# Moving part of a depthwise convolution to GpSimd: 44 taps in two operations each

## The chip, the cores and the metric

The kernel runs on one core of one Trainium2 chip. Its time is the device time of one execution in microseconds, as a median of runs: 2524.02 us before the change (three runs, 2523.73 to 2525.37). The engines are called PE (TensorE, matmul), DVE (VectorE), ACT (ScalarE), POOL (GpSimd) and SP (SyncE, here a queue of loads).

## The reference, cut to what matters

The kernel computes two transformer blocks of two layers each, over 512 tokens of width 1024, in float32. The change touches only the beginning of the first layer, a gated depthwise convolution over time:

```python
def conformer_conv(u, b_glu, w_dw, b_dw, ln_g, ln_b):
    u = u + b_glu
    a, gate = jnp.split(u, 2, axis=-1)
    v = a * jax.nn.sigmoid(gate)
    v = causal_dwconv(v, w_dw, b_dw)      # 31 taps, each channel by itself
    v = layernorm(v, ln_g, ln_b)
    return jax.nn.silu(v)
```

It has 768 channels and 31 taps: the output of a channel at time t is the sum over `back` from 0 to 30 of a weight times the value at t - back. Beside it the layer has a memory attention (four heads over 256 memory rows). Both results, side by side, go through an output projection.

## The kernel before, in words

Channels lie on partitions and time along the columns, so the 768 channels are six tiles of 128 x 512, `conv_v[:, j]` before and `conv_y[:, j]` behind the convolution. A tap of tile j is a shift by `back` columns, a multiplication by one weight per partition and an addition.

All work of the engines is written out by hand in one order per engine; each engine runs its own list, with semaphores between the lists. Weights come in strips of 256 columns: SP loads a strip, ACT writes its high part (`split_high`, L379) and DVE its low part (`split_low`, L410, an instruction that reads two SBUF tensors of 2048 columns). PE multiplies a tile of a strip in three passes of eight matmuls (high by high, low by high, high by low; L444). A strip has two tiles, so six passes.

The stage `Opening` holds the change. Its six GLU strips give the six channel tiles: when PE is through a strip s, ACT forms the sigmoid (L980) and DVE takes the product into `conv_v` (`vector_take`, L987), which frees PE's banks. Then follow a strip for the memory's queries and two for its keys and values. The 31 taps of a tile are shared out:

- PE forms the first 11 taps of tiles 2 to 5 (`taps`, L2203), as matmuls with a diagonal matrix of weights that ACT makes (L2184). Each is two records in the trace. They stand between the passes of the strips, as steps of a generator: two taps, then a pass, and in the sixth step one tap. When a tile's eleven are summed, ACT copies them with the bias to `conv_y` (`begin`, L2213) and signals `conv_begun`. Tiles 0 and 1 are begun by ACT with one tap (L2216).
- DVE adds the other taps, one instruction each (L2228, a multiplication and an addition in place on `conv_y`, which reads `conv_v` and `conv_y`). `ROUNDS` in `Conv` says in which order the tiles' taps go; a round holds one tap of one tile or of two, and a drain ends it. `ROUNDS` in `Opening` says how many rounds follow the taking of each strip; the last ones stand in slots of the memory attention (`vector_between`, `vector_slot`).

DVE's order in a strip s is: take tile s, low part of strip s + 2, then rounds. So a round that is late makes the next take late. PE's taps of tile j wait for the take of tile j (`glu_done`), its third pass of a strip for the low part, and ACT's sigmoid for the take before the last.

When all taps of a tile are in (`convolved`), ACT squares it and PE sums it up for the layer norm, in slots of the memory attention. POOL makes constants at the start, issues small loads, waits until the raw tokens are turned, and then issues the loads of the modulation weights (`modulation.load`, L2046), of which the first two have free slots and the others wait for DVE.

Of the kernel before, what the change touches and what calls it, by code (L numbers as in the profile page):

```python
# [12 lines left out]
ALU = mybir.AluOpType  # L13
AX = mybir.AxisListType

P = 128
D = 1024
KD = D // P
SEQ = 512
# [4 lines left out]
NCONV = CONV // P  # L24
TAPS = 31
# [30 lines left out]
def build(nc, a, out):  # L56
    ctx = ExitStack()
    with ctx:
# [22 lines left out]
        acc = sb("acc", [P, SEQ])  # L81
        accq = sb("accq", [P, SEQ])
# [83 lines left out]
        with ExitStack() as main:  # L166
            conv_v = sb("conv_v", [P, NCONV, SEQ], F32, main)
            sb("conv_end", [P, 2, SEQ], F32, main)
            conv_y = sb("conv_y", [P, NCONV, SEQ], F32, main)
            sb("norm_end", [P, 2, SEQ], F32, main)  # L170
            q_mem0 = sb("q_mem0", [P, 2, SEQ], F32, main)
            diag = sb("diag", [P, 8, P], F32, main)
# [96 lines left out]
        diag_made, taps_summed = Signal("diag_made", "act"), Signal("taps_summed", "pe")  # L269
        mod_rowed, mod_taken = Signal("mod_rowed", "act"), Signal("mod_taken", "act")  # L270
        conv_begun, convolved = Signal("conv_begun", "act"), Signal("convolved", "dve")
        angles_in, tables_made = Signal("angles_in", "dve"), Signal("tables_made", "act")
        squares, roots, highs = Signal("squares", "act"), Signal("roots", "act"), Signal("highs", "act")
        swapped, gates = Signal("swapped", "act"), Signal("gates", "act")
# [753 lines left out]
        class TakeFF(Take):  # L1028
# [15 lines left out]
            def weight(self, tap, s, f):  # L1044
                return col("w_dw_f", self.conv * 3 * 2 * FT + tap * 2 * FT + f * FT + self.first + s)
# [1103 lines left out]
        class Conv:  # L2149

            BY_PE = range(2, NCONV)
            PE_TAPS = 11
            SHARES = (range(0, 8), range(8, PE_TAPS))
            ROUNDS = [((0,), 12), ((0, 1), 18), ((1, 2), 12), ((2, 3), 8), ((3,), 4), ((3, 4), 8), ((4,), 4), ((4, 5), 8), ((5,), 12)]

            def __init__(self):
                self.begun0, self.done0 = conv_begun.reserve(NCONV), convolved.reserve(NCONV)
                self.made0, self.summed0 = diag_made.reserve(2 * len(self.BY_PE)), taps_summed.reserve(2 * len(self.BY_PE))
                left = [TAPS - (self.PE_TAPS if j in self.BY_PE else 1) for j in range(NCONV)]
                self.plan, self.ended = [], []  # L2160
                for tiles, count in self.ROUNDS:
                    for _ in range(count):
                        self.plan.append([(j, TAPS - left[j]) for j in tiles])
                        for j in tiles:
                            left[j] -= 1
                            if not left[j]:
                                self.ended.append(j)
                assert not any(left) and self.ended == sorted(self.ended)

            def weight(self, j, back):  # L2170
                return col("w_dw_a", (TAPS - 1 - back) * NCONV + j)

            def diagonal(self, n):
                return diag[:, n, :] if n < 8 else acc[:, (n - 8) * P:(n - 7) * P]

            def bank(self, j):
                return 7 - (j - self.BY_PE[0]) % 2
# [7 lines left out]
                last.then_inc(diag_made.sem, 1)  # L2185

            def first_diagonals(self, act, part):
                for n in ((0, 1, 2, 3), (4, 5, 6, 7), (8, 9, 10))[part]:
                    last = act.activation(self.diagonal(n), ident[:, :], ACT.Copy, scale=self.weight(self.BY_PE[0], n))
                if part:  # L2190
                    last.then_inc(diag_made.sem, 1)

            def taps(self, pe, mem_turn, glu):
                yield
                pe.wait_ge(lows.sem, mem_turn.low0 + KD // 2)
                for i, j in enumerate(self.BY_PE):
                    pe.wait_ge(glu_done.sem, glu.glu0 + j + 1)
                    if i >= 2:
                        pe.wait_ge(conv_begun.sem, self.begun0 + j - 1)
                    for share, taps in enumerate(self.SHARES):  # L2200
                        pe.wait_ge(diag_made.sem, self.made0 + 2 * i + share + 1)
                        for n in taps:
                            last = pe.matmul(ps[:, self.bank(j), n:SEQ], self.diagonal(n), conv_v[:, j, 0:SEQ - n],  # L2203
                                             start=(n == 0), stop=(n == self.PE_TAPS - 1))
                            if n == taps[-1]:
                                last.then_inc(taps_summed.sem, 1)
                            if n % 2 or n == self.PE_TAPS - 1:
                                yield

            def begin(self, act, j, glu):  # L2210
# [8 lines left out]
            def rounds(self, dve):  # L2219
                begun = 0  # L2220
                for round in self.plan:
                    if round[-1][0] >= begun:
                        begun = round[-1][0] + 1
                        dve.wait_ge(conv_begun.sem, self.begun0 + begun)
                    ended = 0
                    for j, back in round:
                        to = conv_y[:, j, back:SEQ]
                        dve.scalar_tensor_tensor(to, conv_v[:, j, 0:SEQ - back], self.weight(j, back), to, ALU.mult, ALU.add)  # L2228
                        ended += back == TAPS - 1
                    if ended:  # L2230
                        dve.drain().then_inc(convolved.sem, ended)
                    else:
                        dve.drain()  # L2233
                    yield
# [116 lines left out]

        class Opening(Stage):

            ROUNDS = {0: 12, 1: 1, 2: 9, 3: 12, 4: 12, 5: 7, 6: 9, "turn": 1}
            MEM_ROUNDS, BETWEEN_ROUNDS, SLOT_ROUNDS = (4, 0), (1, 1, 1, 1, 1, 1, 1, 1), (1, 1, 2, 1, 1, 1, 1, 1)
            UP, SQUARED = {0: 0, 2: 1, 4: 2, 5: 3, 6: 4, 8: 5}, {1: 0, 3: 1, 5: 2, 6: 3, 7: 4, 9: 5}
            MEANS = 9

# [229 lines left out]
        class Choose:  # L2588

            ROUNDS = TOPK // 8  # L2590

# [355 lines left out]
        opening = Opening(glu, q_run, mem_runs)  # L2947
# [198 lines left out]
        for name, v in vectors:  # L3146
            r0, n = row_of[name], v.shape[0]
# [27 lines left out]
        @block.gpsimd  # L3175
        def _(pool):
            start_signals(pool, "pool")
            pool.memset(eps_rms, RMS_EPS)
            pool.memset(eps_ln, LN_EPS)
            pool.drain().then_inc(eps_in, 1)  # L3180
            pool.memset(ident[:, :], 0.0)
            pool.memset(ones[:, :], 1.0)
            pool.memset(mean_of[:, :], 1.0 / D)
            pool.memset(causal[:, :], 0.0)
            pool.memset(before[:, :], 0.0)
            pool.memset(neg_tri[:, :], -1.0)
            pool.memset(neg_ones[:, :], -1.0)
            pool.memset(vec_rows[:, VT - 1, :], 0.0)
            pool.drain()
            pool.affine_select(out=ident[:, :], in_=ident[:, :], compare_op=ALU.not_equal, fill=1.0, base=0,  # L3190
                               pattern=[[-1, P]], channel_multiplier=1)
            pool.affine_select(out=causal[:, :], in_=causal[:, :], compare_op=ALU.is_ge, fill=MASKED, base=0,
                               pattern=[[-1, P]], channel_multiplier=1)
            pool.affine_select(out=before[:, :], in_=before[:, :], compare_op=ALU.is_ge, fill=MASKED, base=-1,
                               pattern=[[1, P]], channel_multiplier=-1)
            pool.affine_select(out=neg_tri[:, :], in_=neg_tri[:, :], compare_op=ALU.is_ge, fill=0.0, base=0,
                               pattern=[[-1, P]], channel_multiplier=1)
            pool.drain().then_inc(constants_in, 1)
            for to, src in vector_loads:
                pool.dma_start(to, src).then_inc(vectors_in, 16)  # L3200
            pool.dma_start(rope_const, a["rope_const"]).then_inc(tables_in, 16)
            pool.dma_start(gate_bias[0:FOX, :], a["b_f"].rearrange("(h o) -> h o", o=1)).then_inc(tables_in, 16)
            pool.dma_start(cosT[:, :].bitcast(I32), a["positions_2"][0].partition_broadcast(P)).then_inc(tables_in, 16)
            for n, name in enumerate(("lam_q1_2", "lam_k1_2", "lam_q2_2", "lam_k2_2")):
                pool.dma_start(lams[:, n, :], a[name][0].partition_broadcast(P)).then_inc(tables_in, 16)
            pool.wait_ge(turned_heads.sem, opening.raw_turn.turned)
            modulation.load(pool, 0, MOD_PARTS // 2)
            rows.load(pool)
            pool.wait_ge(value_in.sem, fox_mixed.value0 + len(fox_mixed.units))
            pool.wait_ge(max_in.sem, fox_mixed.max0 + 2 * len(fox_mixed.units))  # L3210
            modulation.load(pool, MOD_PARTS // 2, MOD_PARTS // 2)
            output.load(pool, dif_mixed)
# [60 lines left out]
```

## Time and profile before

| | |
|---|---|
| median of three runs | 2524.02 us |
| profiled execution, its own time | 2526.29 us |
| its span, first to last instruction | 2524.2 us |
| opening up to the memory attention | 0 to about 155.7 us |
| memory attention, with the last rounds | about 155.7 to 190.3 us |
| POOL busy, whole span | 76.5 us in 154 instructions |
| granted TensorE clock, mean | 0.998 |

In the profile, a line such as L2228 is a line of the kernel. A row of a timeline merges instructions of one line in a row; it gives the start, the duration from the first start to the last end, the engine, the output and the inputs. Behind it in brackets stands the idle time of the engine before it and what ended that. Busy time of PE is modelled, and its instructions overlap, so the cost of a matmul is read from the starts of what follows.

### The profile page before, as it was taken

To read this page: it belongs to the slowest core of one execution; us is meant where nothing else is said; L and a number is where in the kernel's file an instruction comes from. 1 tells how busy PE (TensorE), PEld (TensorE's weight loads), DVE (VectorE), ACT (ScalarE), POOL (GpSimd) and SP (SyncE) were. 2 spreads that over 40 slices of the span, in tenths; PEclk is the share of its full clock that TensorE was granted. 3 is DMA by queue.
4 is the path that set the end of the run, shared out by engine and by line. 5 is a ranking of instruction groups with operands and counts; after the bars stand their busy time and mean duration, and the time that the engine had idled before them with its cause. 6 is when DMAs were issued, how large, how long until landed. Compare 5 with 4: busy or idle time off the path is not lost.

```text
span 2524.2 us, 30984 instructions
## 1 busy us (share of the span) xinstructions
PE 2487.3 (99%) x12337; PEld 1953.1 (77%) x12337; DVE 1533.2 (61%) x2300; ACT 1053.4 (42%) x1630; POOL 76.5 (3%) x154
## 2 busy tenths in 40 slices
PE   8999999999999999999999999999999999999999
PEld 7667877778777887777777578888878778888887
DVE  6996788777555497868667654333266676433334
ACT  6345333334555342423554744122246674422223
POOL 2000000000000001000000000000000000000000
PEclk9999999999999999999999999999999999999999
DMA  6123366452321346545232023333322213333321
GB/s 180 51 84 100 111 190 191 147 187 84 101 68 55 113 151 201 174 154 158 80 100 68 1 67 100 100 88 96 88 79 75 60 51 86 100 95 89 100 79 56
DMA packets 328127, 262.45 MB, mean 104 GB/s; under 512 B 13690, under 2 KB 312894, under 8 KB 327984
## 3 DMA queue, kind: packets, MB, share of 16 engines
q1 hardware_dynamic: 312288, 206.13, 27.7%
q0 software_dynamic: 15696, 54.34, 6.7%
q8 instruction: 98, 1.61, 0.3%
q14 instruction: 45, 0.37, 0.1%
HBM read 258.32 MB, written 2.12 MB: 103 GB/s over the span
## 4 chain that ended last, share of the span: by engine, by line
PE 88%; DVE 5%; ACT 3%; DVEq 3%; issue 1%; ACTq 0%; DMA 0%; PEldq 0%; PEld 0%
PE ps L444 59%; PE ps L484 7%; PE ps L476 6%; PE ps L480 6%; PE ps L1561 2%; DVE conv_y L2228 2%; PE ps L1601 2%; PE ps L1575 1%; DVEq L2233 1%; PE ps L2739 1%; DVE wL L410 1%; DVEq L1093 0%; DVE tmpA L1103 0%; PE ps L1161 0%; PE ps L2728 0%
## 5 line engine op out<-in xcount | busy, mean ns | idle before, releaser
L410 DVE TENSOR_TENSOR wL<-raw,wH 128x2048 fp32r<-128x2048 f32 (+1 forms) x183 | 410.8, 2245 | 119.3 <-ACT wH L379 113.4
L379 ACT ACTIVATE wH<-raw 128x2048 fp32r<-128x2048 f32 (+1 forms) x183 | 341.9, 1870 | 224.1 <-PE ps L444 89.5
L444 PE MATMUL ps<-hH,wH 128*128 128x512 f32 x1656 | 427.6, 400 | 0.3 <-ACT tmpA L767 0.3
L444 PE MATMUL ps<-hH,wL 128*128 128x512 f32 x1656 | 425.3, 399 | 0.0
L444 PE MATMUL ps<-hL,wH 128*128 128x512 f32 x1656 | 425.2, 399 | 0.0
L444 PEld LDWEIGHTS ps<-hH,wH 128*128 128x128 f32 x1656 | 307.8, 188 | 83.9 <-issue 11.8
L444 PEld LDWEIGHTS ps<-hH,wL 128*128 128x128 f32 x1656 | 309.1, 188 | 80.7 <-issue 8.6
L444 PEld LDWEIGHTS ps<-hL,wH 128*128 128x128 f32 x1656 | 309.2, 188 | 79.5 <-issue 7.2
L1129 DVE TENSOR_TENSOR tmpB<-ps,tmpB 128x512 f32<-128x512 f32 x44 | 30.4, 691 | 228.2 <-PE ps L444 228.2
L1066 ACT ACTIVATE tmpA<-ff_up,cols 128x512 f32<-128x512 f32 x88 | 67.1, 809 | 239.5 <-DVEq L1093 239.5
L476 PE MATMUL ps<-gH,wH 128*128 128x512 f32 x456 | 148.9, 399 | 0.7 <-ACT gH L2290 0.7
L480 PE MATMUL ps<-gH,wL 128*128 128x512 f32 x456 | 147.8, 396 | 0.2 <-DVE wL L410 0.2
L484 PE MATMUL ps<-gL,wH 128*128 128x512 f32 x480 | 139.4, 396 | 0.0
L1103 DVE SCALAR_TENSOR_TENSOR tmpA<-ff_up,cols,tmpA 128x510 f32<-128x510 f32 (+1 forms) x176 | 124.3, 748 | 23.9 <-ACT tmpA L1066 17.1
L2056 DVE SCALAR_TENSOR_TENSOR mod_acc<-mod_ring,silu_c,mod_acc 128x1024 f32<-128x1024 f32 x84 | 107.7, 1282 | 44.0 <-DMA mod_ring<-w_mod 41.4
L1120 ACT ACTIVATE gH<-tmpB 128x512 fp32r<-128x512 f32 x44 | 27.8, 632 | 234.4 <-DVE tmpB L1129 234.4
L444 PE MATMUL ps<-gH,wH 128*128 128x512 f32 x480 | 122.7, 396 | 0.5 <-ACT mod L2085 0.5
L444 PE MATMUL ps<-gL,wH 128*128 128x512 f32 x480 | 122.4, 395 | 0.0
L444 PE MATMUL ps<-gH,wL 128*128 128x512 f32 x480 | 122.4, 395 | 0.0
L853 DVE SCALAR_TENSOR_TENSOR xT<-ps,mod_plus,xT 128x512 f32<-128x512 f32 x56 | 41.2, 749 | 131.5 <-PE ps L484 69.2
L444 PEld LDWEIGHTS ps<-gH,wH 128*128 128x128 f32 x480 | 89.9, 188 | 22.5 <-ACT mod L2085 1.0
L444 PEld LDWEIGHTS ps<-gL,wH 128*128 128x128 f32 x480 | 90.2, 188 | 21.8
(422 smaller groups left out, 3281.1 us busy)
## 6 DMA issues: line engine op xcount, KB each, us to landing
raw<-w_up SPq DMA_DIRECT2D x132, 512.0 KB, 5.2
mod_ring<-w_mod POOLq DMA_DIRECT2D x96, 512.0 KB, 4.3
raw<-w_down SPq DMA_DIRECT2D x32, 1024.0 KB, 5.8
raw<-w_gate SPq DMA_DIRECT2D x44, 512.0 KB, 4.0
raw<-w_down SPq DMA_DIRECT2D x16, 768.0 KB, 4.5
raw<-w_in_even SPq DMA_DIRECT2D x9, 1024.0 KB, 5.2
raw<-w_out SPq DMA_DIRECT2D x8, 1024.0 KB, 5.3
raw<-w_in_odd SPq DMA_DIRECT2D x16, 512.0 KB, 4.6
```

The source lines that it names most:

```text
L379: last = act.activation(wH[:, st.part, 0:st.size], raw[:, st.slot, 0:st.size], ACT.Copy)
L410: last = dve.tensor_tensor(wL[:, st.part, 0:st.size], raw[:, st.slot, 0:st.size], wH[:, st.part, 0:st.size].bitcast(F32), ALU.subtract)
L444: last = pe.matmul(dst, left, right, start=(t == 0 and k == 0), stop=(t == 2 and k == self.kt - 1))
L476: pe.matmul(dst, *operands(wH, srcH, k), start=(k == order[0]), stop=False)
L480: return pe.matmul(dst, *operands(wL, srcH, k), start=False, stop=False)
L484: return pe.matmul(dst, *operands(wH, srcL, k), start=False, stop=(k == order[-1]))
L1066: last = act.activation(tmpA[:, 2 * u + f, :], ff_up[:, 2 * u + f, :], ACT.Identity, bias=self.bias(s, f), scale=self.weight(2, s, f))
L1103: dve.scalar_tensor_tensor(t, ff_up[:, 2 * u + f, 0:SEQ - back], self.weight(2 - back, s, f), t, ALU.mult, ALU.add)
L1561: mm = pe.matmul(ps[:, bank + hh, 0:seen], pair.q[lo:lo + DH, qt * P:qt * P + P], pair.k[lo:lo + DH, 0:seen], start=True, stop=True)
L1601: mm = pe.matmul(self.out(n)[lo:lo + rows, qt * P:qt * P + P], pair.values(k, hh), self.turns[:, t % 2, hh, k * P:k * P + P], start=(k == ...
L2056: dve.scalar_tensor_tensor(mod_acc[:, :], mod_ring[:, u, :], silu_c[:, k:k + 1], mod_acc[:, :], ALU.mult, ALU.add).then_inc(mod_free[u], 1)
L2228: dve.scalar_tensor_tensor(to, conv_v[:, j, 0:SEQ - back], self.weight(j, back), to, ALU.mult, ALU.add)
```

## The change

POOL gets 12 taps of tile 1 and 8 each of tiles 2 to 5, 44 in all. It has no fused instruction here, so each tap is a product into one of two buffers (`acc`, `accq`) and an addition of it onto `conv_y`; the next product is issued ahead of the addition, and a drain follows each pair. POOL waits for `conv_begun` of the tile, and signals `pool_convolved` when its taps of the tile are in. DVE starts on tiles 1 to 5 only behind that signal. PE keeps the first 7 taps of its four tiles instead of 11, and DVE has 112 taps instead of 140, all in rounds of one tile. POOL's work stands ahead of its loads of the modulation weights. DVE's rounds are shared out anew: all 16 of tile 4 behind the query strip, none behind the two memory strips, and tile 5's 16, one each, in the slots of the memory attention, where 22 taps were.

```diff
             BY_PE = range(2, NCONV)
-            PE_TAPS = 11
-            SHARES = (range(0, 8), range(8, PE_TAPS))
-            ROUNDS = [((0,), 12), ((0, 1), 18), ((1, 2), 12), ((2, 3), 8), ((3,), 4), ((3, 4), 8), ((4,), 4), ((4, 5), 8), ((5,), 12)]
+            PE_TAPS = 7
+            SHARES = (range(0, 4), range(4, PE_TAPS))
+            POOL_TAPS = {1: 12, 2: 8, 3: 8, 4: 8, 5: 8}
+            ROUNDS = [((0,), 30), ((1,), 18), ((2,), 16), ((3,), 16), ((4,), 16), ((5,), 16)]
...
+            def first(self, j):
+                return self.PE_TAPS if j in self.BY_PE else 1
+
+            def pool_product(self, pool, j, back):
+                pool.tensor_scalar((acc, accq)[back % 2][:, back:SEQ], conv_v[:, j, 0:SEQ - back], self.weight(j, back), None, ALU.mult)
+
+            def pool_taps(self, pool):
+                for j, count in self.POOL_TAPS.items():
+                    pool.wait_ge(conv_begun.sem, self.begun0 + j + 1)
+                    taps = range(self.first(j), self.first(j) + count)
+                    self.pool_product(pool, j, taps[0])
+                    pool.drain()
+                    for back in taps:
+                        if back != taps[-1]:
+                            self.pool_product(pool, j, back + 1)
+                        to = conv_y[:, j, back:SEQ]
+                        pool.tensor_tensor(to, to, (acc, accq)[back % 2][:, back:SEQ], ALU.add)
+                        pool.drain()
+                    pool.drain().then_inc(pool_convolved.sem, 1)
...
-                            if n % 2 or n == self.PE_TAPS - 1:
+                            if n:
                                 yield
...
-                        dve.wait_ge(conv_begun.sem, self.begun0 + begun)
+                        if begun - 1 in self.POOL_TAPS:
+                            dve.wait_ge(pool_convolved.sem, self.pool0 + list(self.POOL_TAPS).index(begun - 1) + 1)
+                        else:
+                            dve.wait_ge(conv_begun.sem, self.begun0 + begun)
...
-            ROUNDS = {0: 12, 1: 1, 2: 9, 3: 12, 4: 12, 5: 7, 6: 9, "turn": 1}
-            MEM_ROUNDS, BETWEEN_ROUNDS, SLOT_ROUNDS = (4, 0), (1, 1, 1, 1, 1, 1, 1, 1), (1, 1, 2, 1, 1, 1, 1, 1)
+            ROUNDS = {0: 12, 1: 2, 2: 11, 3: 17, 4: 16, 5: 16, 6: 16, "turn": 2}
+            MEM_ROUNDS, BETWEEN_ROUNDS, SLOT_ROUNDS = (0, 0), (1, 1, 1, 1, 1, 1, 1, 1), (1, 1, 1, 1, 1, 1, 1, 1)
...
+            opening.conv.pool_taps(pool)
             pool.wait_ge(turned_heads.sem, opening.raw_turn.turned)
             modulation.load(pool, 0, MOD_PARTS // 2)
```

## Rows read from the trace of the kernel before

**Rows 1.** The page, busy time, share of the span and instructions of each engine.

```profile
PE 2487.3 (99%) x12337; PEld 1953.1 (77%) x12337; DVE 1533.2 (61%) x2300; ACT 1053.4 (42%) x1630; POOL 76.5 (3%) x154
```

**Rows 2.** Stretches: from:to, length, busy by engine, clock, DMA share, GB/s.

```profile
core 0: us, PE busy (x) PEld busy (x) DVE busy (x) ACT busy (x) POOL busy (x), PEclk, DMA share, GB/s
64.50:155.70 91.20, 89.79 (x363) 60.73 (x362) 86.16 (x110) 29.22 (x52) 0.00 (x0) 1.00 0.21 70
```

**Rows 3.** Waits of PE from 30 to 190.3 us, longest first.

```profile
PE ps L1575 <- DVE mem_probs L1706: 1.4, 1, 1.4
```

**Rows 4.** Timeline of DVE, 0 to 400 us: start, duration, instructions.

```profile
40.56 9.76 DVE L2228 SCALAR_TENSOR_TENSOR conv_y<-conv_v,cols,conv_y 128x511 f32<-128x511 f32 x12
...
67.63 13.04 DVE L2228 SCALAR_TENSOR_TENSOR conv_y<-conv_v,cols,conv_y 128x495 f32<-128x495 f32 x18
80.85 0.75 DVE L987 SCALAR_TENSOR_TENSOR conv_v<-ps,cols,tmpA 128x512 f32<-128x512 f32 x1 [0.19 <-issue]
...
101.47 0.75 DVE L987 SCALAR_TENSOR_TENSOR conv_v<-ps,cols,tmpA 128x512 f32<-128x512 f32 x1 [0.18 <-issue]
...
153.46 2.29 DVE L410 TENSOR_TENSOR wL<-raw,wH 128x2048 fp32r<-128x2048 f32 x1
...
285.86 0.75 DVE L2054 TENSOR_SCALAR mod_acc<-mod_ring,silu_c 128x1024 f32<-128x1024 f32 x1
```

**Rows 5.** Timeline of PE, 0 to 400 us, taps of tile 2 and the first of 3.

```profile
69.08 1.87 PE L2203 MATMUL ps<-conv_v,diag 128*128 128x510 f32 x4
...
72.65 1.87 PE L2203 MATMUL ps<-conv_v,diag 128*128 128x508 f32 x4
...
83.33 1.01 PE L2203 MATMUL ps<-conv_v,acc 128*128 128x502 f32 x2
...
86.04 1.88 PE L2203 MATMUL ps<-conv_v,diag 128*128 128x512 f32 x4
```

**Rows 6.** Tile conv_y, DVE's taps: shortest, median and longest in ns.

```profile
L2228 DVE SCALAR_TENSOR_TENSOR conv_y<-conv_v,cols,conv_y x140: 710/729/751, 40.6 to 186.9; 128x501 f32<-128x501 f32 x6, 128x500 f32<-128x500 f32 x6, 128x499 f32<-128x499 f32 x6, 128x498 f32<-128x498 f32 x6
```

**Rows 7.** Groups of POOL by form: busy us, mean ns, idle before.

```profile
L2842 POOL MEMSET affine_rows<- 128x1024 f32 x1 | 1.0, 955 | 928.9 <-PE ps L1601 928.9
...
L3192 POOL TENSOR_SCALAR_AFFINE_SELECT causal<-causal 128x128 f32<-128x128 f32 x1 | 0.3, 289 | 0.0
...
L3181 POOL MEMSET ident<- 128x128 f32 x1 | 0.2, 205 | 0.2 <-issue 0.2
...
L3178 POOL MEMSET small<- 128x1 f32 x1 | 0.1, 99 | 0.8 <-POOLq L3263 0.8
```

**Rows 8.** Timeline of POOL, 0 to 400 us, around a drain and its first loads.

```profile
2.55 0.20 POOL L3188 MEMSET vec_rows<- 128x128 f32 x1
3.03 0.29 POOL L3190 TENSOR_SCALAR_AFFINE_SELECT ident<-ident 128x128 f32<-128x128 f32 x1 [0.28 <-issue]
...
50.34 0.54 POOL L2046 DMA_DIRECT2D mod_ring<-w_mod  x1 [34.66 <-PE ps L1988]
```

**Rows 9.** Timeline of ACT, 30 to 200 us, beginnings of tiles 1 and 5.

```profile
51.33 0.82 ACT L2216 ACTIVATE conv_y<-conv_v,cols 128x512 f32<-128x512 f32 x1 [2.88 <-DVEq L989]
...
144.10 0.69 ACT L2213 ACTIVATE conv_y<-ps,cols 128x512 f32<-128x512 f32 x1 [3.73 <-PE ps L2203]
```

**Rows 10.** Tile mod_ring, DVE's instructions with two and with one SBUF tensor.

```profile
L2056 DVE SCALAR_TENSOR_TENSOR mod_acc<-mod_ring,silu_c,mod_acc x84: 1275/1282/1289, 290.4 to 1167.6; 128x1024 f32<-128x1024 f32 x84
L2054 DVE TENSOR_SCALAR mod_acc<-mod_ring,silu_c x12: 745/748/756, 285.9 to 1139.4; 128x1024 f32<-128x1024 f32 x12
```

**Rows 11.** Stretches of line L2228 alone, DVE busy and clock.

```profile
52.10:64.50 12.40, 5.56 (x8) 1.00 0.53 164
64.50:155.70 91.20, 67.66 (x98) 1.00 0.21 70
```

**Rows 12.** Stretches of line L410 alone, the low parts.

```profile
52.10:64.50 12.40, 1.58 (x1) 1.00 0.53 164
64.50:155.70 91.20, 16.00 (x7) 1.00 0.21 70
```

More of the change, by code:

```diff
@@ L271, in build @@
         conv_begun, convolved = Signal("conv_begun", "act"), Signal("convolved", "dve")
+        pool_convolved = Signal("pool_convolved", "pool")
         angles_in, tables_made = Signal("angles_in", "dve"), Signal("tables_made", "act")
@@ L2151, in build @@
             BY_PE = range(2, NCONV)
-            PE_TAPS = 11
-            SHARES = (range(0, 8), range(8, PE_TAPS))
-            ROUNDS = [((0,), 12), ((0, 1), 18), ((1, 2), 12), ((2, 3), 8), ((3,), 4), ((3, 4), 8), ((4,), 4), ((4, 5), 8), ((5,), 12)]
+            PE_TAPS = 7
+            SHARES = (range(0, 4), range(4, PE_TAPS))
+            POOL_TAPS = {1: 12, 2: 8, 3: 8, 4: 8, 5: 8}
+            ROUNDS = [((0,), 30), ((1,), 18), ((2,), 16), ((3,), 16), ((4,), 16), ((5,), 16)]
             def __init__(self):
                 self.begun0, self.done0 = conv_begun.reserve(NCONV), convolved.reserve(NCONV)
+                self.pool0 = pool_convolved.reserve(len(self.POOL_TAPS))
                 self.made0, self.summed0 = diag_made.reserve(2 * len(self.BY_PE)), taps_summed.reserve(2 * len(self.BY_PE))
-                left = [TAPS - (self.PE_TAPS if j in self.BY_PE else 1) for j in range(NCONV)]
+                left = [TAPS - self.first(j) - self.POOL_TAPS.get(j, 0) for j in range(NCONV)]
                 self.plan, self.ended = [], []
@@ L2173, in diagonal @@
             def diagonal(self, n):
-                return diag[:, n, :] if n < 8 else acc[:, (n - 8) * P:(n - 7) * P]
+                return diag[:, n, :]
             def bank(self, j):
@@ L2187, in first_diagonals @@
             def first_diagonals(self, act, part):
-                for n in ((0, 1, 2, 3), (4, 5, 6, 7), (8, 9, 10))[part]:
+                for n in ((0, 1), (2, 3), (4, 5, 6))[part]:
                     last = act.activation(self.diagonal(n), ident[:, :], ACT.Copy, scale=self.weight(self.BY_PE[0], n))
```

## The prediction

> **What bounds the kernel now.** The page's busy table comes first [rows 1]: PE is busy for 99% of the span, so at first sight whatever PE loses in columns the kernel gains in time. That share is a mean over many stages, so the second view is the table of stretches for the opening, where the edit lies [rows 2]. From 64.5 to 155.7 us PE is busy for 89.79 of 91.20 us and DVE for 86.16: two engines are full side by side at a granted clock of 1.00, and POOL does nothing. The third view is the list of PE's waits from 30 us to the end of the memory attention at 190.3 us; its longest entry is 1.4 us [rows 3], so PE is the bound here as well, but with DVE close behind. The timeline of DVE shows how close [rows 4]: the taking of GLU tile 3 starts at 80.85 us and takes 0.75, and PE starts tile 3's taps, which need it, at 86.04 [rows 5]; the slack is 4.4 us. From one taking to the next (80.85 to 101.47) DVE needs 20.6 us, the pace of PE. A delay of DVE above some 4 us therefore reaches PE.
>
> **PE's part.** A step of two taps and one matmul pass of eight lasts 72.65 - 69.08 = 3.57 us, a step of one tap and one pass 86.04 - 83.33 = 2.71 [rows 5]; a tap costs 0.86 us. Four taps of each of four tiles go: 16 x 0.85 = 13.6 us less, 3.4 us in each strip of six passes (20.5 us becomes 17.1). The number of steps per tile stays six (2, 1, 1, 1, 1, 1 taps instead of 2, 2, 2, 2, 2, 1), so a tile's taps stand beside the same passes as before. ACT makes 16 diagonals fewer, off the path.
>
> **VectorE's part.** 28 taps go at 0.729 us [rows 6]: 20.4 us. Against that, all rounds are now of one tile. Twelve single taps last 9.76 us, 0.81 each, and eighteen of the paired rounds 13.04, 0.72 each [rows 4]; 32 taps were single and 112 are, so 80 x 0.085 = 6.8 us of bubbles come back. DVE by itself saves 13.6 us, as PE does.
>
> **GpSimd's part, the unknown.** It gets 44 products (one input, about 500 columns) and 44 additions (two inputs), and after each pair a drain. No row has POOL at such work. Memsets give a rate for writing alone: 955 ns at 1024 columns, 205 at 128, so 0.84 ns a column over 0.10 us [rows 7], 0.52 us at 500 columns. The select, one input and one output like the product, takes 0.29 us at 128 columns, 1.5 ns a column over the same 0.10: 0.85 us. I bound the product by 0.52 and 0.85, and the addition by 0.52 and, with two inputs each at the select's rate, 1.60. The product reads like the select but tests nothing, so I take the middle, 0.68; of the addition also, 1.06; 1.74 us a tap, bounds 1.04 and 2.45. A drain leaves 0.28 us idle [rows 8]; I add 0.3 a tap where nothing else hides it, and 0.9 at a tile's start for the first product and its drain.
>
> **What POOL does to DVE.** From 52.1 us, when ACT has begun tile 1 [rows 9], POOL works beside a DVE whose taps and low-part subtractions read two SBUF tensors at once. No row shows the two reading together, so I bound it: at nothing, each at its own pace, and at full exclusion, one waits for the other's instruction to end. The rows nearest to it are DVE's own: 1024 columns with one SBUF tensor take 748 ns, with two 1282 [rows 10]. With one operand DVE goes through columns 1.7 times as fast, so a second operand takes the reading that otherwise feeds the faster pace, and a third reader that shares this path finds it full. I take exclusion as the likelier end. That POOL shares it is not shown.
>
> The Trainium skill (SBUF — State Buffer, section SBUF: two separate sides) states it: a VectorE instruction with two SBUF inputs and a GpSimd instruction that reads SBUF contend for one pair of ports, held for the whole instruction. The trace neither confirms nor denies this: POOL is idle in the stretch. By the rule the sum below is +43, without it rival (a). The Trainium skill's GPSIMD Engine Reference (section 3.1 Elementwise — side-by-side cycle accounting) has 4497 ns for an addition of 2048 columns, as an estimate 1.1 us at 500; by it the sum would be +45.
>
> **The sum.** POOL holds DVE up for 44 x 1.74 = 76.6 us, less what falls into DVE's free time. Between 52.1 and 155.7 us DVE spends 5.56 + 67.66 us in taps [rows 11] and 1.58 + 16.00 in subtractions [rows 12], 90.8 of 103.6; 12.8 us are free, and POOL's drains and starts fall beside DVE's turns. DVE's 28 taps fewer give 20.4 (the bubbles of single rounds are then POOL's turns and cost nothing). 76.6 - 12.8 - 20.4 = +43.4 us. Per strip: eight POOL taps 13.9, sixteen DVE taps 11.7, a subtraction 2.3, a take and rests 0.8, 28.7 us where it was 20.6. PE needs DVE's takes (for its taps), banks and low parts, so its own 13.6 us vanish in waiting, which rises to some 10 us a strip. The profiled run took 2526.29 us for a span of 2524.2, 2.3 above the median of 2524.02; the difference goes onto the median: 2524 + 43 = **2567 us**. The POOL bounds give 45.8 - 33.2 = +12.6 (2537) and 107.8 - 33.2 = +74.6 (2599).
>
> **The new wait.** DVE's first tap of tiles 1 to 5 now waits for POOL's last addition to that tile. Behind it in DVE's queue stand the next take, the next strip's low part and all later taps; behind these PE's taps, its third pass, and ACT's next sigmoid. POOL's two first modulation loads, issued at 50.34 us [rows 8], move behind all taps, past 150 us; their first user is at 285.86 [rows 4], which still hides them.
>
> **Rivals.** (a) The engines don't disturb each other and POOL is at its middle pace, 1.74 + 0.3 = 2.04 us a tap. Tile 1 is ready at 52.1 + 0.9 + 24.5 = 77.5 us; DVE gets there, ten single taps behind 67.63 [rows 4], at 75.7. Each later tile takes 0.9 + 16.3 = 17.2 us, PE's strip 17.1. ACT begins tile 5 at 144.10 [rows 9], then 13.6 earlier, POOL has it from 131.2, and it is ready at 148.4. DVE, done with tile 4 and two subtractions, is at the attention at about 149 instead of 155.7 (153.46 and its 2.29 us). There six taps fewer (16 for 22) give 3 us more: -9.7, **2514 us**. For it: PE's and DVE's loads fall alike. Against it: it needs a free reading path. At best, PE's whole saving, 2510.
>
> (b) No disturbance, but POOL is slow: 2.45 + 0.3 = 2.75 us a tap. Tile 5 is ready at 52.1 + 0.9 x 5 + 44 x 2.75 = 178 us, and its first tap stands in the attention's first slot, at 155.7 before: +22.3, less 4.4 for six taps: **2542 us**. It decides from 56.6 + 44t = 160, at 2.35 us a tap. For it: the select's rate. Against: a multiplication tests nothing.
>
> (c) The reading is shared by turns of single columns, so that each is slowed in part; the gains of PE and DVE and the loss cancel: within 5 us of **2524**.
>
> **How the numbers follow.** Exclusion 0.56, (a) 0.24, (b) 0.14, (c) 0.06. About 0.2%, 5 us, is what a measurement of this kernel can tell from no change. Exclusion is slower throughout its bounds; of (b) 0.11 is slower and 0.03 in between; of (a) 0.22 is faster; (c) is split. Faster 0.25, same 0.08, slower 0.67. Both signs hold much, so exclusion's own range is 2537 to 2599; the range of all runs from 2512, which takes in most of (a), to 2590, with about 0.15 outside.
>
> **What would show it.** Right: beside POOL, DVE's taps or the gaps between them grow from 0.73 to well over 1.2 us and fall back when POOL waits; taking to taking is near 28 us; PE's waits on DVE sum to 40 us or more before 200 us; the rest of the span is unmoved. Wrong: taps stay at 0.73 beside POOL's instructions; then the pace of POOL's taps decides between (a) and (b), seen in DVE's waits on POOL. PE's taps should in any case still cost 0.85 us each. A POOL tap outside 1.04 to 2.45 us breaks the bounds.

## The result and the profile after

The changed kernel takes 2584.23 us (median of four runs) against 2524.69 for the kernel before on the same chips: a ratio of 1.0235, interval 1.0217 to 1.0253, or 59.5 us more. The forecast was 2567, slower, with a range of 2512 to 2590. So the side and the range held, but several steps of the way there did not, and their errors ran against each other: that 2567 lies within 18 us of the result is in part luck.

The page of the changed kernel, busy time by engine, against [rows 1]:

```profile
PE 2491.4 (96%) x12305; PEld 1957.2 (76%) x12305; DVE 1547.1 (60%) x2272; ACT 1048.5 (41%) x1614; POOL 228.0 (9%) x242
```

DVE issues 28 instructions fewer and is busy 14 us longer. POOL is busy 151 us more for 88 new instructions, 1.7 us for one. The table of stretches (length, then busy by engine, granted clock, DMA share, GB/s) shows where the time is, against [rows 2]:

```profile
64.50:155.70 91.20, 68.29 (x215) 43.66 (x215) 63.31 (x57) 18.82 (x34) 86.33 (x52) 0.85 0.14 47
155.70:215.60 59.90, 27.06 (x153) 22.75 (x151) 41.68 (x37) 9.07 (x13) 56.57 (x33) 0.72 0.16 53
215.60:250.70 35.10, 30.64 (x281) 22.19 (x281) 27.03 (x57) 20.57 (x49) 1.14 (x2) 0.84 0.18 61
```

Where PE and DVE were full before, neither is now; POOL is, for 143 of 151 us. The output projection starts at 250.66 us instead of 190.29, and from there to the end it is 2333.1 us against 2333.9: all of the loss lies ahead of it. The lists of waits from 50 us (of DVE, the first; of PE from 30 us, the first three; of POOL, all of more than 1 us) say who is last:

```profile
DVE conv_y L2254 <- POOLq L2191: 39.1, 5, 12.9
...
PE ps L445 <- DVE wL L411: 22.1, 2, 14.1
PE ps L2226 <- DVEq L990: 19.4, 3, 10.1
PE ps L1576 <- DVE mem_probs L1707: 11.4, 2, 10.0
...
POOL accq L2177 <- ACT conv_y L2239: 38.2, 1, 38.2
POOL acc L2177 <- issue: 5.2, 22, 1.7
POOL accq L2177 <- issue: 4.0, 21, 0.3
```

PE waits for DVE (its low parts, its takes, its scaled probabilities), DVE waits for POOL at all five tiles, and POOL, after it has started at 53.27 us, waits for nobody: its remaining entries are its own drains. The ring of waits ends at POOL. The profile's chain of work that ended last, as shares by line, says the same. Here it is for the kernel before from 64.5 to 155.7 us, and then for the changed kernel from 53.3 to 215.4 us (a q behind an engine's name is its queue, with its drains):

```profile
by line: DVE conv_y L2228 41.0%; DVEq L2233 30.0%; DVE wL L410 17.6%; issue 5.1%; DVE conv_v L987 3.3%; DVEq L2231 2.8%; DVEq L989 0.2%; DVEq L986 0.1%
...
by line: POOLq L2190 49.3%; POOL conv_y L2189 35.7%; POOLq L2184 6.9%; issue 5.7%; POOL acc L2177 1.3%; POOL accq L2177 1.1%; POOLq L2191 0.1%
```

Before, the chain ran through DVE's work alone; now it runs through POOL's alone. POOL's timeline shows its pace (start, duration, instruction; its first and last instruction, and between them three where DVE waits for it, one beside a low part of DVE and three beside DVE's taps):

```profile
53.27 2.88 POOL L2177 TENSOR_SCALAR accq<-conv_v,cols 128x511 f32<-128x511 f32 x1 [38.15 <-ACT conv_y L2239]
...
88.20 1.25 POOL L2189 TENSOR_TENSOR conv_y<-conv_y,accq 128x503 f32<-128x503 f32 x1
89.62 1.54 POOL L2177 TENSOR_SCALAR accq<-conv_v,cols 128x501 f32<-128x501 f32 x1 [0.17 <-issue]
91.13 1.24 POOL L2189 TENSOR_TENSOR conv_y<-conv_y,acc 128x502 f32<-128x502 f32 x1
...
99.13 3.19 POOL L2177 TENSOR_SCALAR acc<-conv_v,cols 128x504 f32<-128x504 f32 x1 [0.17 <-issue]
...
133.79 1.78 POOL L2177 TENSOR_SCALAR accq<-conv_v,cols 128x503 f32<-128x503 f32 x1 [0.17 <-issue]
135.54 1.62 POOL L2189 TENSOR_TENSOR conv_y<-conv_y,acc 128x504 f32<-128x504 f32 x1
137.33 1.77 POOL L2177 TENSOR_SCALAR acc<-conv_v,cols 128x502 f32<-128x502 f32 x1 [0.17 <-issue]
...
214.23 1.23 POOL L2189 TENSOR_TENSOR conv_y<-conv_y,acc 128x498 f32<-128x498 f32 x1
```

With DVE out of the way a tap takes 91.13 - 88.20 = 2.93 us: an addition of 1.24 and, slower than it, a product of 1.54. Beside DVE's taps it takes 3.5. DVE's timeline, first three single taps beside those last rows, then the larger steps (in brackets the wait before it), against [rows 4]:

```profile
134.22 0.99 DVE L2254 SCALAR_TENSOR_TENSOR conv_y<-conv_v,cols,conv_y 128x491 f32<-128x491 f32 x1
135.29 0.73 DVE L2254 SCALAR_TENSOR_TENSOR conv_y<-conv_v,cols,conv_y 128x490 f32<-128x490 f32 x1
136.10 1.59 DVE L2254 SCALAR_TENSOR_TENSOR conv_y<-conv_v,cols,conv_y 128x489 f32<-128x489 f32 x1
...
96.81 0.74 DVE L2254 SCALAR_TENSOR_TENSOR conv_y<-conv_v,cols,conv_y 128x499 f32<-128x499 f32 x1 [12.95 <-POOLq L2191]
97.73 0.75 DVE L988 SCALAR_TENSOR_TENSOR conv_v<-ps,cols,tmpA 128x512 f32<-128x512 f32 x1 [0.18 <-issue]
98.62 2.29 DVE L411 TENSOR_TENSOR wL<-raw,wH 128x2048 fp32r<-128x2048 f32 x1
...
120.63 0.75 DVE L988 SCALAR_TENSOR_TENSOR conv_v<-ps,cols,tmpA 128x512 f32<-128x512 f32 x1 [0.23 <-issue]
...
145.97 0.75 DVE L988 SCALAR_TENSOR_TENSOR conv_v<-ps,cols,tmpA 128x512 f32<-128x512 f32 x1 [0.23 <-issue]
...
156.55 17.75 DVE L2254 SCALAR_TENSOR_TENSOR conv_y<-conv_v,cols,conv_y 128x497 f32<-128x497 f32 x16 [7.10 <-POOLq L2191]
185.23 17.66 DVE L2254 SCALAR_TENSOR_TENSOR conv_y<-conv_v,cols,conv_y 128x497 f32<-128x497 f32 x16 [8.52 <-POOLq L2191]
215.62 0.74 DVE L2254 SCALAR_TENSOR_TENSOR conv_y<-conv_v,cols,conv_y 128x497 f32<-128x497 f32 x1 [6.38 <-POOLq L2191]
```

The tap that meets POOL's addition (135.54 to 137.16) begins at 136.10 and ends at 137.69, 0.53 us behind it; alone it takes 0.73, so most of it came behind the addition. In the same way POOL's product at 99.13 ends at 102.32, 1.41 us behind DVE's low part of 98.62 to 100.91. The tap beside a product takes 0.99, the third 0.73. Sixteen taps take 17.7 us, 1.11 each instead of 0.81. Tile follows tile after 28.7 us (156.55 to 185.23), which is eight of POOL's taps and its start. So take 3 comes at 97.73 instead of 80.85, and the first tap of tile 5, which stands in the attention's first slot, at 215.62.

Last, PE's timeline, against [rows 5]:

```profile
74.69 1.02 PE L2226 MATMUL ps<-conv_v,diag 128*128 128x510 f32 x2
...
77.41 1.02 PE L2226 MATMUL ps<-conv_v,diag 128*128 128x509 f32 x2
...
98.59 3.78 PE L2226 MATMUL ps<-conv_v,diag 128*128 128x512 f32 x4 [10.15 <-DVEq L990]
...
104.89 1.02 PE L2226 MATMUL ps<-conv_v,diag 128*128 128x510 f32 x2
```

A step of one tap and one pass takes 77.41 - 74.69 = 2.72 us, as before: PE's saving is there, and lost in its waits. Behind a long wait it works at a lower clock: from 98.6 to 104.9 us the granted clock was 0.57, most of it at the 1.2 GHz level, after a wait of 10.15 us, and two taps and a pass took 6.30 us instead of 3.57.

### The profile page after: what moved, and what is told of

It is laid out like the page before. It is cut to its first block, busy times and chain, and to the rows that moved or that the text cites. A ratio compares the mean times of both kernels' runs of the same rounds, so it can differ in the third digit from the quotient of the medians.

```text
span 2583.8 us, 31045 instructions
## 1 busy us (share of the span) xinstructions
PE 2491.4 (96%) x12305; PEld 1957.2 (76%) x12305; DVE 1547.1 (60%) x2272; ACT 1048.5 (41%) x1614; POOL 228.0 (9%) x242
## 4 chain that ended last, share of the span: by engine, by line
PE 88%; POOLq 4%; POOL 3%; issue 2%; ACT 2%; DVE 1%; DVEq 0%; ACTq 0%; PEldq 0%; PEld 0%
PE ps L445 60%; PE ps L485 6%; PE ps L477 6%; PE ps L481 6%; POOLq L2190 3%; POOL conv_y L2189 2%; PE ps L1562 2%; PE ps L1602 2%; PE ps L1576 1%; PE ps L2765 1%; POOLq L2184 0%; PE ps L1162 0%; PE ps L2754 0%; PE ps L460 0%; ACT probsT L1649 0%
## 5 line engine op out<-in xcount | busy, mean ns | idle before, releaser
L2254 DVE SCALAR_TENSOR_TENSOR conv_y<-conv_v,cols,conv_y 128x497 f32<-128x497 f32 (+14 forms) x112 | 109.5, 977 | 45.5 <-POOLq L2191 39.1
L2047 POOL DMA_DIRECT2D mod_ring<-w_mod x96 | 50.8, 530 | 706.2 <-DVE mod_acc L2055 366.0
```

## The experiments

Two theories were on trial. P: POOL's own pace ends last. E, the prediction's: POOL's instructions hold DVE up, and DVE ends last. The runs with scratch work separate them, since nobody waits there for POOL. Differences are of medians, to the kernel before on the same chip.

**POOL without DVE's taps.** In the changed kernel:

```diff
-                        dve.scalar_tensor_tensor(to, conv_v[:, j, 0:SEQ - back], self.weight(j, back), to, ALU.mult, ALU.add)
+                        if back == TAPS - 1:
+                            dve.scalar_tensor_tensor(to, conv_v[:, j, 0:SEQ - back], self.weight(j, back), to, ALU.mult, ALU.add)
...
-                    else:
-                        dve.drain()
```

> The changed kernel, but DVE leaves out all its taps except the last of each tile (6 instead of 112; the convolution is incomplete). Waits, low parts and POOL's 44 taps stay. Theory P (POOL's own pace is what ends last: a tap alone takes about 2.9 us, as in the trace after where DVE waits): POOL's taps of tile 5 end near 53 + 44 x 2.93 + 5 x 1.9 + some waiting on low parts = 197 us instead of 215, and the kernel takes about 2560 us (2550 to 2568). Theory E (the prediction's: DVE is held up by POOL and is itself the last; POOL's pace hides behind it): with DVE nearly free, the time falls below that of before, to 2512 or less.

Measured: 2565.63 us, +40.0 (ratio 1.0156, 1.0141 to 1.0171). POOL's timeline, its first instruction and then the end of it:

```profile
49.20 2.88 POOL L2177 TENSOR_SCALAR accq<-conv_v,cols 128x511 f32<-128x511 f32 x1 [33.23 <-ACT conv_y L2239]
...
188.07 1.54 POOL L2177 TENSOR_SCALAR accq<-conv_v,cols 128x499 f32<-128x499 f32 x1 [0.17 <-issue]
...
190.99 1.54 POOL L2177 TENSOR_SCALAR acc<-conv_v,cols 128x498 f32<-128x498 f32 x1 [0.17 <-issue]
...
193.87 1.23 POOL L2189 TENSOR_TENSOR conv_y<-conv_y,acc 128x498 f32<-128x498 f32 x1
```

POOL needs 2.92 us a tap and is through at 195.1 us, where the attention began at 155.7 before. E alone is out: with six taps and the low parts left on DVE, there is little to be held up, and the kernel is still 40 us late.

**Disturbance alone.** To the kernel before, POOL work on scratch columns, behind the same beginnings of tiles as in the changed kernel (shown for the pairs; the other two have one instruction of the pair alone, with a drain behind each):

```diff
...
+            for j, first, count in ((1, 1, 12), (2, 7, 8), (3, 7, 8), (4, 7, 8), (5, 7, 8)):
+                pool.wait_ge(conv_begun.sem, opening.conv.begun0 + j + 1)
...
+                for back in range(first, first + count):
+                    if back + 1 < first + count:
+                        pool.tensor_scalar(scratch[:, (back + 1) % 2, back + 1:SEQ], scratch[:, 3, 0:SEQ - back - 1],
+                                           opening.conv.weight(j, back + 1), None, ALU.mult)
+                    to = scratch[:, 2, back:SEQ]
+                    pool.tensor_tensor(to, to, scratch[:, back % 2, back:SEQ], ALU.add)
+                    pool.drain()
```

> The kernel before, and beside it 44 products on POOL on scratch columns that nobody waits for, 12 behind the beginning of tile 1 and 8 behind each of tiles 2 to 5. What it costs is disturbance alone. From the trace after, where a DVE tap beside a product takes 0.99 us instead of 0.73: 44 x 0.26 = 11 us less PE's slack of 4, 2531 to 2536 us. Full exclusion for a product of 1.54 us: 44 x 1.54 - 13 free = +55, 2580. No disturbance: 2525.

> The same with 44 additions on POOL on scratch columns instead of the products. From the trace after, where a DVE tap that meets an addition takes 1.59 us instead of 0.73: 44 x 0.86 = 38 us less some 10 to 13 of free time, 2549 to 2553 us. Full exclusion for 1.24 us: 44 x 1.24 - 13 = +42, 2566. No disturbance: 2525.

> The same with 44 pairs of product and addition on scratch columns, in the order of the changed kernel. Three DVE taps went beside one POOL tap in 3.5 us in the trace after, where alone they take 2.3: 1.2 us lost per POOL tap that runs beside DVE's taps, 44 x 1.2 less 10 to 15 free, 2560 to 2570 us. Full exclusion of both instructions: 44 x 2.78 - 13 = +109, 2634. No disturbance: 2525, and then POOL's pace alone explains the changed kernel.

Measured: products 2537.43 us, +11.8 (1.0042, 1.0026 to 1.0059); additions 2559.68, +34.1 (1.0133, 1.0118 to 1.0148); pairs 2573.92, +48.3 (1.0191, 1.0176 to 1.0207). All three came out above the expected span: the products by 1 us, the pairs by 4, the additions by 7 (DVE had no free time to give for them). DVE's taps from 52 us to the end of the attention, grouped (count, then busy us and mean ns), first in the kernel before, then with the products, the additions and the pairs:

```profile
L2228 DVE SCALAR_TENSOR_TENSOR conv_y<-conv_v,cols,conv_y 128x493 f32<-128x493 f32 (+22 forms) x128 | 88.7, 728 | 3.8
...
L1705 DVE TENSOR_SCALAR mem_probs<-mem_probs,small 128x256 f32<-128x256 f32 x8 | 2.8, 353 | 0.6
```

```profile
L2228 DVE SCALAR_TENSOR_TENSOR conv_y<-conv_v,cols,conv_y 128x493 f32<-128x493 f32 (+22 forms) x128 | 100.5, 819 | 3.8
```

```profile
L2228 DVE SCALAR_TENSOR_TENSOR conv_y<-conv_v,cols,conv_y 128x493 f32<-128x493 f32 (+22 forms) x128 | 121.8, 986 | 3.8
```

```profile
L2228 DVE SCALAR_TENSOR_TENSOR conv_y<-conv_v,cols,conv_y 128x493 f32<-128x493 f32 (+22 forms) x128 | 136.2, 1097 | 3.8
...
L1705 DVE TENSOR_SCALAR mem_probs<-mem_probs,small 128x256 f32<-128x256 f32 x8 | 5.0, 620 | 0.6
L2025 DVE SCALAR_TENSOR_TENSOR mL<-ps,cols,mH 128x256 fp32r<-128x256 f32 x8 | 3.5, 480 | 2.0 <-ACT mH L2018 1.7
```

The taps grow by 11.8, 33.1 and 47.5 us, and the kernel by 11.8, 34.1 and 48.3: the lengthening of DVE's taps passes whole into the time, which fits the chain of the kernel before, in DVE's work alone. For 44 instructions that is 0.27 us a product, 0.78 an addition, 1.10 a pair. Other DVE instructions are held too. L1705, an instruction with one SBUF input, goes from 353 ns before to 620 with the pairs, but that is a mean of two kinds: two of its eight met an addition of POOL and took 1.38 and 1.39 us, five took 0.35 as before, and one 0.42. The first of them, beside its addition:

```profile
201.65 1.24 POOL L3219 TENSOR_TENSOR mod_ring<-mod_ring 128x502 f32<-128x502 f32 x1
201.66 1.38 DVE L1705 TENSOR_SCALAR mem_probs<-mem_probs,small 128x256 f32<-128x256 f32 x1
```

L2025, whose first input is in PSUM, stays at 480, though six of its eight ran beside an addition. So disturbance alone would also have lost: 48.3 less the 13.6 us that DVE saves is +34.7, an estimate, since no run has the pairs and the savings without the waits. And P without any disturbance is out as well, since pace alone gives 40.0 of the 59.5 us.

**Why a product holds so much less than it lasts.** The same with copies (`pool.tensor_copy`) instead of products:

> The kernel before with 44 copies on POOL on scratch columns, 12 and then 8 per tile as in the run with products (a copy of 500 columns took 0.86 us where DVE did little). It asks why a product of 1.54 us holds DVE for only some 0.27 us. Theory I (POOL's number of inputs decides: one SBUF input holds DVE little, two hold it throughout): at most the products' price, 2526 to 2537 us. Theory W (an instruction of POOL that reads SBUF holds DVE for its whole length, and the product is an exception for another reason): 44 x 0.86 less PE's slack of 4, about 2558 us.

Measured: 2534.47 us, +7.7 against 2526.78 (1.0034, 1.0020 to 1.0049), 0.18 us a copy. That is within theory I's range and 24 us under theory W's number, so W is out. From the copy to the product the length grows from 0.86 to 1.54 us and the price from 0.18 to 0.27, and the intervals of the two (5 to 12 and 7 to 15 us) overlap. An addition, with 1.24 us between them in length, costs 0.78, so length alone doesn't decide. POOL's number of SBUF inputs fits all three, but it isn't shown by itself, as the operations differ too. What the 0.2 to 0.3 us consist of stays open.

**Lengths by form.** To the kernel before, in a stretch where DVE does little:

```diff
...
+            pool.wait_ge(columns_taken, 2)
+            for n in (500, 250):
...
+                pool.tensor_scalar(one, two, cols[:, 0:1], None, ALU.mult)
+                pool.drain()
+                pool.tensor_scalar(one, two, 0.5, None, ALU.mult)
+                pool.drain()
+                pool.tensor_tensor(one, one, two, ALU.add)
+                pool.drain()
+                pool.tensor_copy(three, two)
+                pool.drain()
...
```

> The kernel before, and on POOL at about 28 to 40 us, beside little work on DVE, one instruction each of four forms at 500 and at 250 columns: product with a weight per partition, product with a constant, addition of two tensors, copy. It is for their lengths; the time should stay within 2 us of before. If the weight per partition is what makes the product slow, the constant product takes under 0.9 us at 500 columns and the other 1.5; if the product is slow as such, both take 1.5. Addition 1.2, copy 0.5 to 0.9.

```profile
30.42 1.54 POOL L3215 TENSOR_SCALAR accq<-sinT,cols 128x500 f32<-128x500 f32 x1 [14.28 <-ACTq L2426]
32.12 1.60 POOL L3217 TENSOR_SCALAR accq<-sinT 128x500 f32<-128x500 f32 x1 [0.16 <-issue]
33.87 1.26 POOL L3219 TENSOR_TENSOR accq<-accq,sinT 128x500 f32<-128x500 f32 x1
35.28 0.86 POOL L3221 COPY memK<-sinT 128x500 f32<-128x500 f32 x1
```

The product is slow as such: a constant in place of the weight per partition takes 1.60. (The time was 2527.57 in its one run, 2 us above the median before and near the highest run of it, 2527.39.)

**Without the products.** The changed kernel, with POOL adding the shifted values themselves:

```diff
-                    self.pool_product(pool, j, taps[0])
-                    pool.drain()
...
-                        if back != taps[-1]:
-                            self.pool_product(pool, j, back + 1)
...
-                        pool.tensor_tensor(to, to, (acc, accq)[back % 2][:, back:SEQ], ALU.add)
+                        pool.tensor_tensor(to, to, conv_v[:, j, 0:SEQ - back], ALU.add)
```

> The changed kernel with POOL's products left out: it adds the shifted values as they are (so 44 taps have weight 1). Theory P: POOL's tap falls from 3.5 to some 1.8 us beside DVE's taps, it is no longer last, and what remains is the additions' hold on DVE, 44 x 0.86 = 38, less 28 taps (20.4) and free time (10): about +8, 2528 to 2536 us. Theory E with full exclusion of additions: 44 x 1.24 - 12.8 - 20.4 = +21, 2546.

Measured: 2545.42 us, +19.7 (1.0077, 1.0064 to 1.0091). POOL is no longer last: DVE waits for it nowhere, and POOL itself waits for ACT to begin tiles 2 to 5:

```profile
POOL conv_y L2185 <- ACT conv_y L2232: 33.3, 4, 12.5
```

That is theory E's mechanism, DVE held and last. That it is E's number too (+21) is luck: E has 44 x 1.24 = 54.6 us of hold less 33.2, and the run with additions gives 34.1 of hold less 13.6, +20.5. My expectation under P was low because it again subtracted free time that DVE doesn't have, and left out the bubbles of the single rounds (6.8 us).

**Fewer POOL taps, PE at 11.**

```diff
-            PE_TAPS = 7
...
-            POOL_TAPS = {1: 12, 2: 8, 3: 8, 4: 8, 5: 8}
+            PE_TAPS = 11
...
+            POOL_TAPS = {1: 12, 2: 4, 3: 4, 4: 4, 5: 4}
...
```

> The changed kernel, but PE keeps its 11 taps of tiles 2 to 5, and POOL has 4 instead of 8 of each (28 in all); DVE's 112 stay. Theory P: POOL has tile 5 ready near 53 + 28 x 3.4 + 5 x 1.9 = 158 us instead of 215, so although PE gets 13.6 us of work back the time falls to 2527 to 2535 us. Theory E with the measured lengths of POOL's instructions (28 x 2.78 - 12.8 - 20.4 = +45): about 2570.

Measured: 2552.44 us, +26.7 (1.0108, 1.0092 to 1.0123): a miss for both. Giving PE its work back and taking 16 taps from POOL gains 33 us, where theory P looked for 49 or more. The waits of DVE and of POOL:

```profile
DVE conv_y L2254 <- POOLq L2191: 13.0, 1, 13.0
...
POOL accq L2177 <- ACT conv_y L2236: 19.4, 3, 9.4
```

DVE's one wait is at tile 1, for its twelve taps, and ends at 96.98 us; behind it DVE waits for POOL nowhere. I had POOL going on without a pause. It waits 19.4 us for ACT to begin tiles 3 to 5 (at 121.41, 141.93 and 159.72 us): its four taps of a tile take some 14 us, less than the time between two beginnings, and the first of these beginnings is late because take 3 had to follow DVE's wait. An estimate from these numbers: in the 13.0 us of DVE's wait POOL does 13.0 / 2.93 = 4.4 taps that hold nobody, so the hold is 23.6 x 1.10 = 26.0, and 26.0 + 13.0 - 13.6 = +25.4, against 26.7 measured.

**A few taps only.** PE at 11, POOL with 6 taps of tile 1, DVE with 134:

```diff
-            PE_TAPS = 7
...
-            POOL_TAPS = {1: 12, 2: 8, 3: 8, 4: 8, 5: 8}
...
+            PE_TAPS = 11
...
+            POOL_TAPS = {1: 6}
...
```

> The kernel before, with POOL forming only the first 6 DVE taps of tile 1 (DVE 134 instead of 140, PE's 11 stay), and DVE's rounds ordered so that tile 1 starts after 24 taps of tile 0. Theory P with the locks as in the trace after: each POOL tap costs DVE 0.26 + 0.86 = 1.1 us and spares it 0.73, less 2 to 5 us of free time in that stretch: within 4 us of before, 2520 to 2528. Theory E (2.78 us held per tap): 6 x 2.78 - 4.4 - 5 = +7, 2532. No disturbance: 4 us less, 2520.

Measured: 2530.32 us, +4.6 (1.0019, 1.0010 to 1.0027), 2 us above the expected span and not a gain. 6 x 1.10 held, less 6 x 0.73 spared, plus 18 more single rounds at 0.085: +3.7. No version ahead of the kernel before came out of these runs, and the price fits that: a POOL tap holds DVE for 1.10 us and spares it 0.73, where DVE is the last.

## Why the prediction was right, and where not

- **What held.** PE's tap costs the same (2.72 us for a step of 2.71), and DVE's single rounds cost 0.81 where POOL is still idle. The stretch behind 250.66 us is unmoved although POOL's loads now go out at 216 us.
- **The bound before was misread.** The prediction took PE as the bound, with 4.4 us of slack for DVE. The chain above ran through DVE from 64.5 to 155.7 us, and in the runs with additions and pairs the lengthening of DVE's taps came out whole, with no 4.4 us taken off. The slack, read at one take, was no buffer for the whole. The 12.8 us of free time counted DVE's taps and subtractions alone; with takes and all else DVE is busy for 96.47 of the 103.6 us, and what is left holds the drains between its own taps:

```profile
52.10:155.70 103.60, 102.19 (x425) 70.83 (x424) 96.47 (x127) 39.28 (x76) 0.00 (x0) 1.00 0.25 81
```

- **POOL's price failed.** The addition was taken as 1.06 us and measured 1.24, within its bounds; the product was taken as 0.68, bounded by 0.85, and measured 1.54. A tap alone takes 2.93 us, above the bound of 2.45. The select at 128 columns was no upper bound for a product at 500. (That a tap takes two instructions on POOL is how the change is written; no run has another form.) With 2.78 us in place of 1.74 the prediction's own sum makes 122.3 - 33.2 = +89, 2613 us, above its range. So the low price and the full exclusion offset each other, and the near hit is luck to that extent.
- **Full exclusion failed for the product.** "I take exclusion as the likelier end" comes near for additions (0.78 us of hold for 1.24); a product holds DVE for 0.27 us only. By full exclusion the measured lengths would have given 44 x 2.78 = 122 us of hold; on scratch it was 48.3. The term in the sum was 76.6. Against it the sum set 12.8 us of free time, which gave nothing, and 20.4 us of taps, where 13.6 is what remains when the bubbles of the single rounds count.
- **Who ends last failed.** The sum let POOL's pace hide behind DVE. In fact DVE waits 39.1 us for POOL, the mechanism of rival (b), which had its turning point right, 2.35 us a tap against 2.93 measured. Pace alone makes +40.0 (measured), hold alone +34.7 (the estimate above); together they make +59.5 and not the sum, since while DVE waits it isn't held. The chain says whose the 59.5 are: POOL works without a break from 53.27 to 215.46 us, 162.2 us; without DVE's taps it did so from 49.20 to 195.10, 145.9. So 40.0 are POOL's pace, and of the other 19.5 nearly all is that POOL starts 4.1 us later and needs 16.3 us more beside DVE's taps (20.4 in the two profiled executions). That is the prediction's mechanism turned round: DVE holds POOL, and what POOL takes from DVE is hidden behind POOL's pace.
- **The other rivals.** (a) is out, since DVE's taps are lengthened beside POOL's instructions, with scratch work too. (c), reading shared so that each is slowed in part, resembles the product's rows (1.54 to 1.78 for it, 0.73 to 0.99 for the tap), but not the addition's, and its forecast of no change is out.
- **The signs:** PE's waits on DVE sum to 27.4 us before 200 us, where 40 or more were forecast; with the two long ones that end at 205.36 and 217.45 us they are 51.5. Taking to taking is 22.9 and 25.3 us from take 3 on, where near 28 was forecast; the 28.7 from tile to tile agrees with the forecast by the wrong engine's sum. Taps "well over 1.2 us" came only where one met an addition (1.59): the pattern is 0.73, 0.99, 1.59, a pitch of 1.11.
- **The attention:** six taps fewer there were to save 3 to 4.4 us in the rivals; it took 35.0 us instead of 34.6. PE came to it from a wait of 10 us at a clock of 0.50 (215.6 to 222 us), and DVE waited 4.8 us for PE's logits, 0.2 before. That this is what took up the saving is not shown.

The Trainium skill's page SBUF — State Buffer, section SBUF: two separate sides, has the pair of ports held for the whole instruction of either engine. The traces agree, as far as they go, for the POOL addition at 135.54 above and for the DVE low part that held up the product at 99.13. They differ for products and copies, which hold DVE for 0.27 and 0.18 us of their 1.54 and 0.86. The Trainium skill's GPSIMD Engine Reference, section 4.1 Engine selection, calls one-input instructions roughly line-rate; the product here took 1.54 us for 501 columns, longer than the addition (1.24), and DVE has an instruction with one SBUF tensor at 0.75 us for 1024 columns [rows 10], so the trace doesn't agree for a product.

## What to carry to other kernels

Work moved to an idle engine isn't free when the two engines hold each other up, as here: measure first what the moved instruction costs the engine that it is to relieve, with scratch work that nobody waits for; if the hold (here 1.10 us) is above what is spared (0.73), no split pays for as long as the busy engine is the one that ends last (an argument from the prices; the three splits that were run all lost). Price an instruction that the trace doesn't show by one of its own kind and size, and let its upper bound be wide. And ask separately for the pace of the new chain and for its disturbance: either alone is enough for a loss here. Before all that, ask the chain that ended last, and not busy shares, which engine sets the pace: here it was DVE, at 86.16 of 91.20 us busy beside a PE at 89.79.

## What the runs showed of the hardware that was not expected

- A POOL product of 500 columns takes 1.54 us, an addition of two tensors 1.26, a copy 0.86; the product at 250 columns takes 0.92, the copy 0.39.
- An addition on POOL, which reads two SBUF tensors, cost the kernel 0.78 us by holding DVE's taps, and a product or a copy, which read one, 0.27 or 0.18. In the other direction a POOL product waited for DVE's low part to end (3.19 us instead of 1.54).
- A DVE instruction with one SBUF input was held by an addition as well (1.38 us instead of 0.35); one with its first input in PSUM was not (480 ns and 480).
- Behind long waits of PE in the changed kernel the granted clock was low: 0.57 from 98.6 to 104.9 us after a wait of 10.15, and 0.50, the 1.2 GHz level, from 205.3 to 209.0 after one of 14.11.
